# Longer chunks in a state-space scan, and feed-forward weights converted to bf16 in HBM, in a Trainium2 encoder block

## The diff under test

The state-space layer goes from chunks of 8 steps to chunks of 16: 256 chunks are the columns of modulation, scan and demodulation, a chunk fills two halves (kt) of 128 partitions, and the two directions and the cosine and sine parts share instructions. The tables are made in 16 batches of two groups, spread over all 64 attention iterations; both halves of the rotated input table are made with six products and evictions a batch, and the part within a chunk is no longer a masked product but a Toeplitz kernel, made with small products, stored to HBM and loaded back with overlapping strides. The preamble of the tables runs during the projection. Eviction of the transposed attention output moves from ScalarE to VectorE. The gates of the scan stage are spread anew, with six ahead of the first group, and its h blocks and weights are loaded earlier. GpSimd's queue converts the feed-forward weights to bf16 from HBM to HBM while attention runs, and ScalarE's queue fetches the copies at the start of the feed-forward part. The transposes after GELU go in 8 steps through four banks, not 16 through two.

```diff
+        def gates_before(g):
+            return min(128, 6 + (g * 116) // 32) if g < 33 else 128
...
 
-            def wm(g):
-                b, gi = g // 4, g % 4
-                PE.wait_ge(tab_done, 8 * b + 4)
-                if g >= 1:
-                    PE.wait_ge(wev_done, g)
-                if g >= 2 and g % 2 == 0:
-                    PE.wait_ge(Mm_done, g // 2)
+
+
+            def wt(b, e):
+                n = 6 * b + e
+                PE.wait_ge(tab_done, 4 * b + (2 if e < 4 else 4))
+                if n >= 2:
+                    PE.wait_ge(wev_done, n - 1)
+                pW = bank(6 + n % 2)
+                if e < 4:
+                    gi, kt = e // 2, e % 2
+                    for d in range(2):
+                        ins = PE.matmul(pW[:, d * 256:(d + 1) * 256], lhsT=raw[b % 2][:, d, gi, (1 - kt) * 128:(2 - kt) * 128],
+                                        rhs=IJ, start=True, stop=True)
+                else:
+                    c0 = 1024 + (e - 4) * 256
+                    ins = PE.matmul(pW, lhsT=IJ[:, 128:256], rhs=stage[b % 2][:, :, c0:c0 + 256], start=True, stop=True)
+                ins.then_inc(wt_done, 1)
+
+
+            def kw(b):
+                pK = bank(5)
+                PE.wait_ge(tab_done, 4 * b + 2)
+                PE.wait_ge(attnT_done, 2 * b + 1)
+                if b >= 1:
+                    PE.wait_ge(kev_done, b)
                 for d in range(2):
-                    PE.matmul(bank(6)[:, d * 256:(d + 1) * 256], lhsT=raw[b % 2][:, d, gi, :], rhs=IJ, start=True, stop=True)
-                for d in range(2):
-                    c0 = (g % 2) * 256 + d * 128
-                    ins = PE.matmul(bank(7)[:, c0:c0 + 128], lhsT=raw[b % 2][:, d, gi, :], rhs=raw[b % 2][:, 2 + d, gi, :],
-                                    start=True, stop=True)
-                ins.then_inc(wm_done, 1)
+                    for kt in range(2):
+                        for gi in range(2):
+                            c0 = 256 + ((d * 2 + kt) * 2 + gi) * 16
+                            PE.matmul(pK[:, c0:c0 + 16], lhsT=raw[b % 2][:, d, gi, kt * 128:(kt + 1) * 128],
+                                      rhs=Cb[:, 2 * b + gi, :], start=True, stop=True)
+                for gi in range(2):
+                    for d in range(2):
+                        k0 = 0 if d == 0 else 240
+                        ins = PE.matmul(pK[0:16, 384 + gi * 16:400 + gi * 16], lhsT=raw[b % 2][:, d, gi, k0:k0 + 16],
+                                        rhs=Cb[:, 2 * b + gi, :], start=d == 0, stop=d == 1)
+                ins.then_inc(kw_done, 1)
...
-                b, o = tab_at(it)
+                b, o = it // 4, it % 4
+                if o == 0 and b >= 1:
+                    kw(b - 1)
                 if it + 1 < len(its):
                     scores(it + 1)
-                if o in (2, 4):
-                    wm(4 * b + o - 2)
+                if o == 0 and b >= 1:
+                    wt(b - 1, 4)
+                if o >= 2:
+                    wt(b, 2 * o - 4)
                 out(it)
-                if o in (2, 4):
-                    wm(4 * b + o - 1)
+                if o == 0 and b >= 1:
+                    wt(b - 1, 5)
+                if o >= 2:
+                    wt(b, 2 * o - 3)
                 if it >= 2 and it % 2 == 0:
-                    ao_tr(it // 2 - 1)
-            ao_tr(NT - 1)
+                    ao_tr(it // 2 - 1, it // 4)
+            kw(15)
+            wt(15, 4)
+            wt(15, 5)
+            ao_tr(NT - 1, 16)
 
         def pe_scan():
             def S(g):
                 T = tabr[g % 3]
-                PE.wait_ge(tb_in[g % 3], 16 * (g // 3 + 1))
+                PE.wait_ge(tb_in[g % 3], 48 * (g // 3 + 1))
+                if g >= 2:
+                    PE.wait_ge(mod_done, 2 * (g - 1))
                 for d in range(2):
-                    n = 2 * g + d
-                    if n >= 2:
-                        PE.wait_ge(mod_done, n - 1)
-                    PE.matmul(bank(4 + 2 * d), lhsT=T[:, d * 256:d * 256 + 128], rhs=X[:, g, :], start=True, stop=True)
-                    PE.matmul(bank(5 + 2 * d), lhsT=T[:, d * 256 + 128:d * 256 + 256], rhs=X[:, g, :],
-                              start=True, stop=True).then_inc(S_done, 1)
+                    pS = bank(4 + 2 * (g % 2) + d)
+                    for v in range(2):
+                        for kt in range(2):
+                            c0 = kt * 512 + d * 256 + v * 128
+                            ins = PE.matmul(pS[:, v * 256:(v + 1) * 256], lhsT=T[:, c0:c0 + 128], rhs=X[:, kt, g, :],
+                                            start=kt == 0, stop=kt == 1)
+                ins.then_inc(S_done, 1)
 
             def O(g):
                 pY, T = bank(g % 2), tabr[g % 3]
                 PE.wait_ge(gs_done, 2 * (g + 1))
                 if g >= 2:
                     PE.wait_ge(ycm_done, g - 1)
-                for cb in range(4):
+                for cb in range(2):
                     cs = slice(cb * 128, (cb + 1) * 128)
-                    o = pY[:, cb * 128:(cb + 1) * 128]
-                    PE.matmul(o, lhsT=X[:, g, cs], rhs=T[:, 1024:1152], start=True, stop=False)
+                    o = pY[:, cb * 256:(cb + 1) * 256]
+                    for kt in range(2):
+                        PE.matmul(o, lhsT=X[:, kt, g, cs], rhs=T[:, 2048 + kt * 256:2304 + kt * 256], start=kt == 0, stop=False)
                     for d in range(2):
-                        PE.matmul(o, lhsT=Gc[g % 2][d][:, cs], rhs=T[:, 512 + d * 128:640 + d * 128], start=False, stop=False)
-                        ins = PE.matmul(o, lhsT=Gs[g % 2][d][:, cs], rhs=T[:, 768 + d * 128:896 + d * 128],
+                        PE.matmul(o, lhsT=Gcs[g % 2][d][:, 0, cs], rhs=T[:, 1024 + d * 256:1280 + d * 256], start=False, stop=False)
+                        ins = PE.matmul(o, lhsT=Gcs[g % 2][d][:, 1, cs], rhs=T[:, 1536 + d * 256:1792 + d * 256],
                                         start=False, stop=d == 1)
                 ins.then_inc(O_done, 1)
...
             PE.wait_ge(attn_done, 64)
+            for q in range(gates_before(0)):
+                gate(q)
             PE.wait_ge(attnT_done, 32)
-            PE.wait_ge(wev_done, 32)
-            PE.wait_ge(Mm_done, 16)
-            PE.wait_ge(P_done, len(score_no))
-            PE.wait_ge(gz_done, 8)
+            PE.wait_ge(kev_done, 16)
+            PE.wait_ge(wev_done, 96)
+            PE.wait_ge(gz_done, 4)
             S(0)
             for g in range(32):
                 if g + 1 < 32:
                     S(g + 1)
-                gate(4 * g)
-                gate(4 * g + 1)
+                q0, q1 = gates_before(g), gates_before(g + 1)
+                for q in range(q0, q0 + 2):
+                    gate(q)
                 if g >= 1:
                     O(g - 1)
-                gate(4 * g + 2)
-                gate(4 * g + 3)
+                for q in range(q0 + 2, q1):
+                    gate(q)
+            for q in range(gates_before(32), 126):
+                gate(q)
             O(31)
+            for q in range(126, 128):
+                gate(q)
...
+            def w_evac(b, e):
...
+                if e < 4:
+                    gi, kt = e // 2, e % 2
+                    A.copy(out=stage[b % 2][:, gi, kt * 512:(kt + 1) * 512], in_=bank(6 + n % 2)).then_inc(wev_done, 1)
+                else:
+                    c0 = 1536 + (e - 4) * 256
+                    A.copy(out=stage[b % 2][:, :, c0:c0 + 256], in_=bank(6 + n % 2).rearrange("p (g c) -> p g c", g=2)).then_inc(wev_done, 1)
...
+        def act_load_gu():
+            A.wait_ge(cast_out, 16 * 18)
+            A.wait_ge(br_done, 128)
+            A.wait_ge(yg_done, 32)
+            for c, (m0, w) in enumerate(CH):
+                ms = slice(m0 * 128, (m0 + w) * 128)
+                A.dma_start(out=wfg[:, :, ms], in_=bfg_d[c]).then_inc(wgu_in[c], 16)
+                A.dma_start(out=wfu[:, :, ms], in_=bfu_d[c]).then_inc(wgu_in[c], 16)
+
+        def act_load_down():
+            A.wait_ge(out_done, 64)
+            for k in range(4):
+                A.wait_ge(x2_out[k], 16 * 8)
+            for c, (m0, w) in enumerate(CH):
+                A.dma_start(out=wfd[:, m0:m0 + w, :], in_=bfd_d[c]).then_inc(wfd_in[c], 16)
...
+                if i == 10:
+                    pre0()
...
+                if i == 22:
+                    pre7()
...
+            def k_evac(b):
+                DV.wait_ge(kw_done, b + 1)
+                if b >= 2:
+                    DV.wait_ge(kp_out[b % 2], 144 * (b // 2))
+                DV.tensor_copy(out=Kst[b % 2].rearrange("p d k g h -> p (d k g h)"), in_=bank(5)[:, 256:384])
+                for gi in range(2):
+                    g = 2 * b + gi
+                    ins = DV.scalar_tensor_tensor(out=L0[b % 2][0:16, gi, :], in0=ident_f[0:16, 0:16], scalar=C("dcol")[0:16, g:g + 1],
```

(179 more changed lines are left out.)

451 lines of the change are left out of this document (183 added, 268 removed).

## The program it belongs to

```python
def s5_scan(u, lam_re, lam_im, log_dt, b_re, b_im):
    lam = lax.complex(lam_re.astype(jnp.float32), lam_im.astype(jnp.float32))
    dt = jnp.exp(log_dt.astype(jnp.float32))[:, None]
    lam_bar = jnp.exp(lam * dt)
    ...
    bu = jnp.einsum('blgh,gph->blgp', u.astype(jnp.complex64), b_bar)
    ...
    _, h = lax.associative_scan(combine, (a, bu), axis=1)
    return h
...
        h = rmsnorm(x, norm1_g[layer])
        proj = h @ w_in[layer]
        q, k, v, u, g_attn, g_ssm = jnp.split(proj, SPLITS, axis=-1)
        ...
        attn = windowed_gqa(q, k, v, attn_sink[layer]).astype(x.dtype)
        ssm = bidirectional_s5(u, ...)   # y = gelu(Re(C(h_f + h_b)) + D u); y * sigmoid(y @ w_glu)
        merged = (jax.nn.sigmoid(g_attn) * (attn @ w_attn_branch[layer])
                  + jax.nn.sigmoid(g_ssm) * (ssm @ w_ssm_branch[layer]))
        x = x + merged @ w_out[layer]
        h2 = rmsnorm(x, norm2_g[layer])
        x = x + (jax.nn.silu(h2 @ w_ffn_gate[layer]) * (h2 @ w_ffn_up[layer])) @ w_ffn_down[layer]
    return rmsnorm(x, norm_f_g)
```

## Where the time went without the edit

| | us |
|---|---|
| median of 3 runs | 2280.35 (2275.91 to 2285.2) |
| profiled execution | 2283.74 |
| its span, slowest core | 2282.6 (cores 2264.6 to 2282.6) |
| busy: TensorE, weight loads, VectorE | 1942.9, 917.8, 1122.0 |
| busy: ScalarE, GpSimd | 728.5, 563.5 |
| DMA: HBM read, written | 162.67 MB, 68.16 MB |

### One profiled run, no edit

How to read it: one execution, slowest core, us unless ns; L and a number is a source line. 1 busy time by engine, 2 the same in 40 slices (tenths; PEclk the granted TensorE clock), 3 DMA queues, 4 the chain that set the end, 5 groups by cost and what they waited for, 6 DMA issues and landing times.

```text
span 2282.6 us, 30766 instructions; the slowest of 8 cores (2264.6 to 2282.6 us)
## 1 busy us (share of the span) xinstructions
PE 1942.9 (85%) x10184; PEld 917.8 (40%) x10184; DVE 1122.0 (49%) x1843; ACT 728.5 (32%) x1210; POOL 563.5 (25%) x504
## 2 busy tenths in 40 slices
PE   3777797785677788857999877999999999999998
PEld 2444433332333343432433333444444444444443
DVE  3555557777799999824555522232323232323222
ACT  2333365454566666650000111121212121212111
POOL 1000003333687878822233320000000000000000
PEclk9999956555789899978999989999999999999999
DMA  6333401112323323166555699211111111111101
GB/s 151 101 102 102 94 27 43 42 42 63 97 82 96 99 77 92 66 146 177 188 191 176 154 199 165 74 46 65 47 66 47 65 47 65 47 58 54 48 28 47
DMA packets 72553, 203.98 MB, mean 89 GB/s; under 512 B 5200, under 2 KB 31312, under 8 KB 66768
## 3 DMA queue, kind: packets, MB, share of 16 engines
q1 hardware_dynamic: 47920, 173.17, 23.3%
q0 software_dynamic: 24480, 28.84, 9.0%
HBM read 162.67 MB, written 68.16 MB: 101 GB/s over the span
## 4 chain that ended last, share of the span: by engine, by line
PE 72%; DVE 9%; DMA 7%; issue 6%; ACT 5%; POOL 1%; another core or an unknown queue 1%; DVEq 0%; SPq 0%; ACTq 0%; POOLq 0%
PE psum L642 13%; PE psum L628 13%; PE psum L623 13%; PE psum L507 9%; PE psum L565 5%; DVE arena L949 4%; PE psum L553 3%; PE psum L348 3%; DMA arena<-w_fu 2%; PE psum L370 2%; PE psum L410 2%; DMA arena<-tabs 2%; DVE arena L305 2%; DVE arena L1158 2%; DMA arena<-w_out 1%
## 5 line engine op out<-in xcount | busy, mean ns | idle before, releaser
L623 PE MATMUL psum<-arena 128*128 128x512 bf16 x1408 | 334.7, 381 | 16.4 <-DMA arena<-w_fu 16.3
L1211 DVE TENSOR_TENSOR arena<-psum,arena 128x512 bf16<-128x512 f32 x176 | 121.7, 691 | 444.1 <-PE psum L628 444.1
L628 PE MATMUL psum<-arena 128*128 128x512 bf16 x1408 | 334.6, 381 | 0.0
L642 PE MATMUL psum<-arena 128*128 128x512 bf16 x1408 | 309.1, 382 | 13.8 <-DMA arena<-w_fd 13.8
L507 PE MATMUL psum<-arena 128*128 128x512 bf16 x1024 | 259.5, 412 | 67.2 <-ACT arena L768 67.2
L820 ACT ACTIVATE arena<-psum 128x512 f32<-128x512 f32 x176 | 105.0, 596 | 468.1 <-PE psum L623 468.1
L1326 POOL TENSOR_SCALAR arena<-arena 128x1 f32<-128x1 f32 x64 | 12.2, 190 | 912.5 <-ACT arena L828 556.1
L642 PEld LDWEIGHTS psum<-arena 128*128 128x128 bf16 x1408 | 138.4, 98 | 183.2 <-issue 19.3
L623 PEld LDWEIGHTS psum<-arena 128*128 128x128 bf16 x1408 | 136.6, 98 | 177.7 <-issue 20.0
L628 PEld LDWEIGHTS psum<-arena 128*128 128x128 bf16 x1408 | 138.4, 98 | 168.2 <-issue 3.6
L507 PEld LDWEIGHTS psum<-arena 128*128 128x128 bf16 x1024 | 105.0, 105 | 207.1 <-issue 110.5
(11 more groups left out here) (137 smaller groups left out, 2685.5 us busy)
## 6 DMA issues: line engine op xcount, KB each, us to landing
arena<-x SPq DMA_DIRECT2D x64, 512.0 KB, 4.5
arena<-x2s SPq DMA_DIRECT2D x64, 512.0 KB, 4.4
sgs<-arena SPq DMA_DIRECT2D x16, 1024.0 KB, 5.6
arena<-sgs SPq DMA_DIRECT2D x16, 1024.0 KB, 8.9
x2s<-arena SPq DMA_DIRECT2D x32, 512.0 KB, 5.4
y<-arena SPq DMA_DIRECT2D x32, 512.0 KB, 2.6
tabs<-arena SPq DMA_DIRECT2D x8, 1152.0 KB, 4.5
arena<-tabs SPq DMA_DIRECT2D x32, 288.0 KB, 2.8
```

Of the source, the lines that this page charges most:

```text
L623: ins = PE.matmul(bank(mo % 2), lhsT=wfg[:, k, ms], rhs=hh[:, k, :], start=k == 0, stop=k == 7)
L628: ins = PE.matmul(bank(2 + mo % 2), lhsT=wfu[:, k, ms], rhs=hh[:, k, :], start=k == 0, stop=k == 7)
L642: ins = PE.matmul(bank(4 + half), lhsT=aT[:, mo, sub * 128:(sub + 1) * 128], rhs=wfd[:, mo, half * 512:(half + 1) * 512], start=mo == 0, s ...
L1211: DV.tensor_tensor(out=aT[:, mo, :], in0=bank(2 + mo % 2), in1=sgf[mo % 2], op=ALU.mult).then_inc(aT_done, 1)
```

## Timing with the edit

Change in run time: +2.8%.

The changed kernel is slower. Its median is 2345.22 us (fastest 2341.86) against 2282.77 us for the kernel before in the same comparison. The ratio is 1.0277, with a 95% interval of 1.0256 to 1.0298. The profiled execution has a span of 2340.8 us on its slowest core. Some executions of each kernel here fall in a slower state, with a lower granted clock on the cores of one die or both; the ratios compare the other executions only, while a median is taken over all of them.

A forecast was written before the change was run, and what follows sets the result against it. TensorE was to bind the scan stage, with 257.8 us of gates plus output products. Terms -68 - 12 - 25 - 4 + 15 + 8 = -86 us gave about 2194 us, range 2140 to 2250.

The forecast's parts named there:

- the projection: Projection stage: the table preamble moves in, where VectorE has room; 8 us more.
- the feed-forward entry and part: Feed-forward entry: bf16 copies halve the bytes read, against TensorE waits of 16.3 and 13.8 us for weights; 25 us less.
- the gap before the scan: Scan entry, TensorE busy 5.66 of 30 us: six early gates and earlier loads fill part; 12 us less.
- the GELU stage: Transition through GELU and the transposes: keeps its wait for the output weights; 4 us less.
- The scan's term: Scan and gates stage: VectorE and GpSimd leave the path, TensorE binds; 68 us less.
- the wait for the sigmoids: Scan stage: gate products on TensorE wait 67.2 us for ScalarE's sigmoids; forecast to go, taken as 68 us less.
- Attention's own work: Attention: more rotation products, small kernel products, three times the ScalarE evictions, conversion on the DMA engines; 15 us more.
- The strongest way to the other side: Slower case: attention 60 us longer, preamble 15, scan gains only 50, nothing elsewhere; 2305 us; chance of slower 0.04.

## Looking back

### Why the prediction was wrong

The prediction said 86 us less, 2194 us; the kernel took 2345 against 2283 us, 62 us more. The direction was wrong. Two steps failed above all: the scan stage was to lose its wait and got another, and attention was to pay 15 us and paid 44. By the medians of the stages the scan is 89 us off its term (21 longer, not 68 shorter), attention 29, the feed-forward entry and part 25, the projection 16; the gap before the scan and the GELU stage came out 18 us better than forecast.

**The main cause of the slowdown is an interaction of the two halves of the change in attention, worth 57 us.** Chunks of 16 without the conversion took 0.9995 of the time before, and the conversion without the new chunks 0.9986; together they take 1.0277. Attention lasts 271.2 us before, 271.0 with the conversion alone, 258.3 with the chunks alone, and 315.3 with both. In the Toeplitz kernel's stores each batch of tables sends about 960 pieces of 32 bytes, in eight stores, from SyncE's queue; while the conversion filled the DMA engines to 90.6%, SyncE needed 26 to 29 us in four batches on end to issue these eight, not 5.6. The store of the batch's large tables stands behind them, and ScalarE and VectorE waited 76.7 and 59.6 us for table buffers. With the same bytes in one store of 128 pieces of 256 bytes to another place in HBM (the scan then reads other data), the conversion still running, attention took 258.4 us and the kernel 2282.51 us, and neither engine waited for a table buffer in attention. So the cause is the form of these stores, many small pieces in several stores, and not their bytes or the conversion's bandwidth. Whether the pieces or the number of stores counts more, no run tells apart. The Trainium skill (DMA: Bandwidth & Descriptors, Queues, rings and completion order) says that a DMA engine takes turns between its queues packet by packet, a packet there being several descriptors. No trace here shows the turns; what they show is that from 345 to 460 us 4310 transfers under 512 bytes passed with the conversion and 7588 without it.

**The scan's term was wrong: 68 us less was forecast, and the stage got 21 us longer.** The argument was that VectorE and GpSimd leave the path and the wait for the sigmoids goes. Both happened: the wait at the gate products fell from 67.2 to 0.6 us. But a new wait of 85.7 us stood in its place, for the tables of the next group. This is the step that failed: the forecast let TensorE's own products bind the stage once the other engines were off the path, and gave the load of the tables no term. Those tables grew from 288 to 640 KB a group, and come in three loads instead of one. A buffer is asked for again when an output product is done, and the next group's first product comes after only one or two gate products, where it had been two. In one group the output products were done at about 754.5 us, one gate product took 1.9 us, and the next group waited until 760.7; the load of before, one of 288 KB, landed in 2.8 us (median). On the slowest core the groups with two gate products behind the output, as before, still waited 1.3 us each (median of 18, 33 us in all), and those with one waited 3.6 us (median of 11, 42 us in all). So the larger load alone makes a wait, and the new spread of the gate products adds, by an estimate from these two medians, 25 us. No run took the two apart.

With a fourth buffer, the wait fell to 10.3 us, the granted clock rose from 0.91 to 0.97, and the stage took 313.6 us, 74 us less than before the change. That is near the 68 us of the forecast, but not for its reason alone: the wait at the gate products went from 67.2 to 3.5 us, some waits for tables came instead, and 1024 gate products that had kept TensorE busy 259.5 us took 235.4, at a mean of 383 ns each and not 412, which the forecast did not have. In part the nearness is luck. The gate products before:

```profile
L507 PE MATMUL psum<-arena 128*128 128x512 bf16 x1024 | 259.5, 412 | 67.2 <-ACT arena L768 67.2
```

**The feed-forward entry and part were forecast 25 us shorter, and together stayed level.** The weights did come in time: the feed-forward part took 932.4 us instead of 961.2. But ScalarE issued twelve loads ahead of the norm's first square and was held 40 us, of which TensorE stood 39.10; merge and entry took 290.6 us instead of 261.9. With the same copies fetched by GpSimd's queue, at 0.9 us for each issue, merge and entry took 262.9 us. The step that failed was to count the bytes of a fetch and not the time of the engine that asks for it.

**Attention's own work was forecast to cost, and it gained.** Fifteen us more were expected of added products and evictions and conversion traffic. Without the conversion, the stage became 13 us shorter (258.3 against 271.2). The table work was spread evenly over all iterations and VectorE relieved of the preamble and the masked product; that these are the reasons is argued, no run takes them apart. The cost came from the conversion meeting the new stores, 57 us, and from neither alone.

**The projection was forecast 8 us longer and got 23.5 us longer**, in every kernel with the new chunks (308.1 to 309.7 against 284.7 us; 285.1 with the conversion alone). The chain of waits shows the start of each quarter's u products: the steps between them were 62.6, 61.9 and 56.6 us and are now 70.8, 72.9 and 57.6. The first two steps, which hold the preamble, grew by 19 us together; the third, without preamble, grew by 1 us. Copies of u into the scan's input now take 1225 ns instead of 692 on VectorE, eight of them. So most is the preamble of the tables, by reading alone; no run took it away.

**The gap before the scan was forecast 12 us shorter and became 26.6 us shorter; the stage of GELU and transposes gained 7.6 us against 4 forecast.** Both terms had the right sign.

The strongest way to the other side that the prediction named, at 2305 us, had attention 60 us longer with added TensorE work and conversion traffic on its path, a preamble of 15 us, and a scan that still gains 50 us. The conversion traffic and the preamble were right in kind; the added TensorE work cost nothing, and the scan's trouble was its table loads, not its chain across engines. It was given too little weight, with a chance of 0.04 for slower.

With the conversion left out and four table buffers the kernel took 2184.33 us, close to the 2194 of the forecast. That does not bear its sum out: this kernel has no faster feed-forward part, its attention is 13 us shorter where 15 us more were forecast, and its projection is 23 us longer where 8 were.

### What to carry to other kernels

When two streams of DMA are to share a stretch, count the stores and pieces of the smaller one, not its bytes: eight stores of about 960 pieces of 32 bytes a batch did not lengthen attention on DMA engines that were mostly free, and cost 57 us in all beside a conversion. When a stage's work is halved, look next at its buffers' turn-around: the time from the release of a buffer to its next use, against the issue and landing of the load into it. One more buffer was worth 95 us here. A fetch also costs the engine that issues it: the same twelve held ScalarE 40 us and GpSimd 11 us, so look at what waits behind a run of issues.

### What the runs showed of the hardware that was not expected

- The same copies from HBM (ten of 1 MB, two of 512 KB) cost ScalarE 2.8 to 9.3 us each to issue after the first three, 40 us for all twelve, and GpSimd 0.9 us each.
- Eight small stores took SyncE 5.6 us to issue while the DMA engines were mostly free, and 26 to 29 us in four batches on end while the conversion filled them to 90.6%.
- Stores of 1 MB took 14.6 us to land beside the conversion and 4.0 us without it, while attention kept its length to 0.1 us.
- The granted clock of the scan stage rose from 0.91 to 0.97 with the waits for tables gone, and some 23 us of the 95 us gained are busy time of TensorE, with the same 1669 products in both.
